# Second mixture of experts: products grouped by tile width, a 64-slot expert moved to third place, the last two experts added by one-hot products

## What was changed

The order of the visits is changed: rank 5, an expert of 64 slots, comes third, behind two wide ones. In a wide expert the products of two loads' weights are now issued as all of the 64-column form, then all of the 32-column form, instead of alternating by slice; both slots of the pair are released in the second part. The last two visits (6 and 7, counted from 0) are both added to the tokens by one-hot products now, visit 6 in the middle of the last down, and the six others are written to memory; the gather of the rows starts when these are written and the second weight slice of gate 7 has been used. The last six loads go to ring slots 2 to 7 instead of 0 to 5, and the buffers of the last expert's activations and rows move to other places.

```diff
@@ -89,6 +89,7 @@
 
 
 BIG = 5
+RANK = [0, 1, 5, 2, 3, 4, 6, 7]
 MRING = 10
 PARTS = ((0, 3), (3, 6), (6, 9), (9, 11))
 MLOADS = [(0, "gate", s) for s in range(4)]
@@ -108,7 +109,8 @@
 for _u in MORDER:
     for _j in range(3):
         MUSED[_u + (_j,)] = len(MUSED) + 1
-MPASSES = [len([u for u in range(96) if u % MRING == n]) for n in range(MRING)]
+MSLOT = [n % MRING for n in range(90)] + [2, 3, 4, 5, 6, 7]
+MPASSES = [MSLOT.count(n) for n in range(MRING)]
 assert len(MLOADS) == len(MNTH) == 96 and sorted(MORDER) == sorted({(x, k) for x, k, _ in MLOADS})
 
 
@@ -360,21 +362,21 @@
         aTA = reg(1312, FFE, 64)
         backm = reg(2048, 4, D)
         junk2 = reg(6144, D)
-        Gw2 = reg(20480, 2, 128)
+        Gw2 = [reg(20480, 2, 128), reg(31936, 2, 128)]
         xrow = reg(20736, 2, D)
         ys64 = reg(24320, 512)
         grow = reg(24832, D)
         XSm = reg(25856, KT, MROWS)
         glA = reg(31232, 704)
         sgA = reg(32256, 704)
-        GT2 = reg(32960, N)
+        GT2 = [reg(32960, N), reg(30976, N)]
         brow2 = xT[:, 0:4, :].rearrange("p a b -> p (a b)")
         ws = WS.rearrange("p a b -> p (a b)")
         mring = [reg(2048 + 3072 * n, 3072) if n < 6 else ws[:, 3072 * (n - 6):3072 * (n - 5)] for n in range(MRING)]
-        aTL = mring[6][:, 0:64 * FFE].rearrange("p (i s) -> p i s", i=FFE)
-        ysL = mring[7][:, 0:512]
+        aTL = reg(6144, FFE, 64)
+        ysL = reg(7168, 512)
         KW2 = small[:, 896:928].rearrange("p (q e) -> p q e", q=4)
-        kw2 = small[:, 928:932]
+        kw2 = [small[:, 928:932], small[:, 932:936]]
         SPAN = 288
         CAP64 = 64
         rows1 = nc.dram_tensor("expert_rows_m", (8 * SPAN, D), F32, kind="Internal").ap()
@@ -623,7 +625,7 @@
                 eng.wait_ge(S(f"back{j}"), 16 * n)
 
         def wide(x):
-            return x < BIG
+            return RANK[x] < BIG
 
         def sg_done(x):
             return sum(3 if wide(y) else 2 for y in range(x))
@@ -659,7 +661,7 @@
             def m_sweep():
 
                 def place(x):
-                    return sp.value_load(offs[0:1, 8 + x:9 + x], min_val=0, max_val=7) if x else 0
+                    return sp.value_load(offs[0:1, 8 + RANK[x]:9 + RANK[x]], min_val=0, max_val=7) if x else 0
 
                 def freed(x, kind, s):
                     if s < 3:
@@ -668,7 +670,7 @@
                         sp.wait_ge(S(f"m_{kind}"), x + 1)
 
                 for n, (x, kind, s) in enumerate(MLOADS):
-                    slot = n % MRING
+                    slot = MSLOT[n]
                     if n == 0:
                         sp.wait_ge(S("mm_free"), START["out1"] + 4)
                     if n in (6, 7, 8):
@@ -678,7 +680,7 @@
                     if s == 0:
                         e = place(x)
                     if n >= MRING:
-                        freed(*MLOADS[n - MRING])
+                        freed(*MLOADS[max(u for u in range(n) if MSLOT[u] == slot)])
                     src = m_weights(e, kind, s)
                     sp.dma_start(mring[slot][:, 0:src.shape[1]], src).then_inc(S(f"ring{slot}"), 16)
 
@@ -1163,8 +1165,8 @@
             def m_sweep():
 
                 def loaded(u):
-                    slot, n = MNTH[u] % MRING, MNTH[u] // MRING
-                    pe.wait_ge(S(f"ring{slot}"), 16 * (PASSES[slot] + n + 1))
+                    slot, n = MSLOT[MNTH[u]], MNTH[u]
+                    pe.wait_ge(S(f"ring{slot}"), 16 * (PASSES[slot] + MSLOT[0:n + 1].count(slot)))
                     return mring[slot]
 
                 def used(last, x, kind, s):
@@ -1172,31 +1174,52 @@
 
                 def gate_or_up(x, kind):
                     banks, xg = P[0:3] if kind == "gate" else P[3:6], XG2[:, x % 2]
-                    for s in range(4):
-                        w = loaded((x, kind, s))
-                        for k in range(2 * s, 2 * s + 2):
-                            wk_ = w[:, FF * (k % 2):FF * (k % 2) + FF]
-                            for h in range(2):
-                                for t in range(2):
-                                    c0 = 704 * t + 352 * h
-                                    last = mm(banks[h][64 * t:64 * t + 64, 0:352], xg[:, k, 0:64], wk_[:, c0:c0 + 352],
-                                              k == 0, k == KT - 1)
-                            if wide(x):
-                                last = narrow(banks[2], xg[:, k, 64:96], k, wk_)
-                        used(last, x, kind, s)
+                    for s0 in (0, 2):
+                        w = {}
+                        for s in (s0, s0 + 1):
+                            w[s] = loaded((x, kind, s))
+                            for k in (2 * s, 2 * s + 1):
+                                for h in range(2):
+                                    for t in range(2):
+                                        c0 = FF * (k % 2) + 704 * t + 352 * h
+                                        last = mm(banks[h][64 * t:64 * t + 64, 0:352], xg[:, k, 0:64],
+                                                  w[s][:, c0:c0 + 352], k == 0, k == KT - 1)
+                            if not wide(x):
+                                used(last, x, kind, s)
+                        for s in (s0, s0 + 1) if wide(x) else ():
+                            for k in (2 * s, 2 * s + 1):
+                                last = narrow(banks[2], xg[:, k, 64:96], k, w[s][:, FF * (k % 2):FF * (k % 2) + FF])
+                            used(last, x, kind, s)
+
+                def scatter(j, ys):
+                    for c in range(2):
+                        for h in range(2):
+                            hp = slice(64 * h, 64 * h + 64)
+                            last = mm(P[2 * c + h][:, :], GT2[j][hp, 128 * c:128 * c + 128], ys[hp, :], j == 0, j == 1)
+                    return last
 
                 def down(x):
                     aT = aTA if x < 7 else aTL
-                    for s, (i0, i1) in enumerate(PARTS):
-                        w = loaded((x, "down", s))
-                        for i in range(i0, i1):
-                            wi = w[:, D * (i - i0):D * (i - i0) + D]
-                            for t in range(2):
-                                last = mm(P[6][64 * t:64 * t + 64, :], aT[:, i, :], wi[:, 512 * t:512 * t + 512],
-                                          i == 0, i == FFE - 1)
-                            if wide(x):
-                                last = narrow_down(P[7], aTB[:, i, :], i, wi)
-                        used(last, x, "down", s)
+                    for s0 in (0, 2):
+                        w = {}
+                        for s in (s0, s0 + 1):
+                            w[s] = loaded((x, "down", s))
+                            for i in range(*PARTS[s]):
+                                for t in range(2):
+                                    c0 = D * (i - PARTS[s][0]) + 512 * t
+                                    last = mm(P[6][64 * t:64 * t + 64, :], aT[:, i, :], w[s][:, c0:c0 + 512],
+                                              i == 0, i == FFE - 1)
+                            if not wide(x):
+                                used(last, x, "down", s)
+                        for s in (s0, s0 + 1) if wide(x) else ():
+                            for i in range(*PARTS[s]):
+                                c0 = D * (i - PARTS[s][0])
+                                last = narrow_down(P[7], aTB[:, i, :], i, w[s][:, c0:c0 + D])
+                            used(last, x, "down", s)
+                        if x == 7 and s0 == 0:
+                            pe.wait_ge(S("m_ys"), ys_done(7))
+                            pe.wait_ge(S("m_act"), 8)
+                            scatter(0, ys64)
 
                 for x, kind in MORDER:
                     if kind == "gate":
@@ -1207,10 +1230,12 @@
                         wait(pe, "m_act", x)
                         gate_or_up(x, kind)
                         if x == 0:
-                            pe.wait_ge(S("one_hot"), 3)
+                            pe.wait_ge(S("one_hot"), 4)
                             b = job("gt1", 0)
-                            for c in range(2):
-                                last = turn(b[:, 128 * c:128 * c + 128], Gw2[:, c, :])
+                            for j in range(2):
+                                for c in range(2):
+                                    at = 256 * j + 128 * c
+                                    last = turn(b[:, at:at + 128], Gw2[j][:, c, :])
                             done(last)
                     else:
                         pe.wait_ge(S("m_at"), x + 1)
@@ -1220,14 +1245,9 @@
                             pe.wait_ge(S("mm_free"), START["gt1"] + 1)
                         down(x)
                 pe.wait_ge(S("m_ys"), ys_done(8))
-                pe.wait_ge(S("m_act"), 8)
                 assert START["last1"] == tick.n
                 tick.n += 1
-                for c in range(2):
```

(51 more changed lines are left out.)

## The program it belongs to

```python
def _swiglu(h, wg, wu, wd):
    return (jax.nn.silu(h @ wg) * (h @ wu)) @ wd

def _moe(h, router, wg, wu, wd):
    ...
    probs = jax.nn.softmax((hf @ router).astype(F32), axis=-1)
    top_p, top_i = lax.top_k(probs, TOP_K_2)
    top_p = top_p / jnp.sum(top_p, -1, keepdims=True)
    gates = jnp.sum(jax.nn.one_hot(top_i, N_EXPERTS_2, dtype=F32) * top_p[..., None], axis=1)
    out = jnp.zeros_like(hf)
    for e in range(N_EXPERTS_2):
        out = out + gates[:, e:e + 1] * _swiglu(hf, wg[e], wu[e], wd[e])
    return out.reshape(b, s, d)
...
            f = _moe(h, moe_router[i], moe_w_gate[i], moe_w_up[i], moe_w_down[i])
        h = _layer_norm(DN_ALPHA * h + f, ln2_g[l], ln2_b[l])
```

## Baseline

| | |
|---|---|
| time, median of 3 | 2831.24 us (2830.93 to 2832.09) |
| the profiled execution | 2827.09 us, span 2825.3 us |
| TensorE busy, whole span | 2619.2 us (93%) |
| VectorE / ScalarE / GpSimd busy | 866.6 / 521.4 / 370.0 us |
| moved by DMA | 720.64 MB, mean 255 GB/s |
| first expert product of this stage begins | about 2455 us |

### One profiled run, no edit

How to read it: one execution, slowest core, us unless ns; L and a number is a source line. 1 busy time by engine, 2 the same in 40 slices (tenths; PEclk the granted TensorE clock), 3 DMA queues, 4 the chain that set the end, 5 groups by cost and what they waited for, 6 DMA issues and landing times. The chain is left out here.

```text
span 2825.3 us, 38566 instructions
## 1 busy us (share of the span) xinstructions
PE 2619.2 (93%) x15501; PEld 1518.7 (54%) x15501; DVE 866.6 (31%) x1608; ACT 521.4 (18%) x1064; POOL 370.0 (13%) x487
## 2 busy tenths in 40 slices
PE   7999999998999999999898689999999999899995
PEld 4446766686333433334333268778887778622232
DVE  4666255212111111111111135541012546322124
ACT  2111122301212112111121031331002232200001
POOL 2010234100111111101111100211010021000000
PEclk9999999999999999999999899999999999899998
DMA  7334220337999999999999951236533211679997
GB/s 254 135 142 163 103 90 30 118 121 286 408 419 420 419 420 419 419 420 419 419 420 419 419 188 60 68 131 225 165 133 107 90 61 38 273 272 421 355 411 321
DMA packets 165400, 720.64 MB, mean 255 GB/s; under 512 B 13108, under 2 KB 42384, under 8 KB 103648
## 3 DMA queue, kind: packets, MB, share of 16 engines
q1 hardware_dynamic: 158576, 699.44, 62.6%
q0 software_dynamic: 6240, 18.50, 1.7%
q10 hardware_dynamic: 400, 0.15, 0.0%
HBM read 705.07 MB, written 12.98 MB: 254 GB/s over the span
## 5 line engine op out<-in xcount | busy, mean ns | idle before, releaser
L774 PE MATMUL P<-R 128*64 128x512 f32 (+12 forms) x7568 | 1051.3, 437 | 82.2 <-DMA R<-in_w_down 25.9
L774 PEld LDWEIGHTS P<-R 128*64 128x64 f32 (+5 forms) x7568 | 498.9, 145 | 599.1 <-issue 453.0
L774 PE MATMUL P<-R,WS 128*128 128x256 f32 (+2 forms) x1932 | 515.3, 430 | 11.3 <-DMA R<-in_moe_w_down 4.1
L2666 ACT ACTIVATE R<-P 128x512 f32<-128x512 f32 (+3 forms) x410 | 199.0, 490 | 1763.2 <-PE P L774 1422.3
L774 PE MATMUL P<-WS,R 128*32 128x256 f32 (+6 forms) x2776 | 464.8, 497 | 31.9 <-DMA WS<-in_w_down 12.7
L774 PEld LDWEIGHTS P<-R,WS 128*128 128x128 f32 (+1 forms) x1932 | 360.0, 190 | 150.4 <-issue 102.1
L774 PE MATMUL P<-xT,WS 128*128 128x256 f32 (+2 forms) x1728 | 400.2, 385 | 9.3 <-ACT xT L2666 3.5
L774 PEld LDWEIGHTS P<-xT,WS 128*128 128x128 f32 (+2 forms) x1728 | 317.5, 188 | 71.0 <-issue 21.1
L774 PEld LDWEIGHTS P<-WS,R 128*32 128x32 f32 (+3 forms) x2776 | 166.0, 134 | 288.0 <-issue 227.5
L1788 DVE TENSOR_TENSOR R<-P,R 128x512 f32<-128x512 f32 (+2 forms) x158 | 88.4, 573 | 575.8 <-PE P L774 480.4
L3216 POOL PARTITION_BROADCAST R<-R x180 | 120.6, 670 | 703.4 <-DVE R L1788 323.3
(11 more groups left out here) (210 smaller groups left out, 878.1 us busy)
## 6 DMA issues: line engine op xcount, KB each, us to landing
R<-in_w_gate_up SPq DMA_DIRECT2D x167, 1024.0 KB, 26.5
WS<-in_w_gate_up SPq DMA_DIRECT2D x89, 1024.0 KB, 26.6
R<-in_w_down SPq DMA_DIRECT2D x85, 1024.0 KB, 26.6
WS<-in_w_in SPq DMA_DIRECT2D x60, 1024.0 KB, 7.5
WS<-in_w_down SPq DMA_DIRECT2D x43, 1024.0 KB, 26.5
R<-in_moe_w_gate SPq DMA_DIRECT2D x24, 1408.0 KB, 12.0
WS<-in_w_mod SPq DMA_DIRECT2D x24, 1024.0 KB, 7.6
R<-in_moe_w_up SPq DMA_DIRECT2D x16, 1408.0 KB, 11.6
```

What stands on the lines that cost most here:

```text
L774: return nc.tensor.matmul(out, lhsT, rhs, start=start, stop=stop, skip_group_check=True)
L2666: return nc.scalar.activation(out, in_, f, **kw)
```

## Measured

The edit saved 0.62% of the run time.

The changed kernel takes 2815.11 us (median of 4, 2810.77 to 2815.91) against 2831.66 us of the kernel before (median of 4 on the same occasion). The medians differ by 16.6 us; the ratio of the runs is 0.9938, with a 95% interval of 0.9921 to 0.9955, which puts the gain between 12.7 and 22.4 us. The profiled execution has a span of 2813.3 us.

What follows compares the result with a forecast made beforehand. Second experts' stage: a run of matmuls bounds it to 2757 us, then weight loads, rows and gather set the end. Terms 7 + 12 - 5 + 4 = 18 us, nearly all on the path, gave 2813 us, range 2804 to 2823.

Steps and rivals of the forecast that it cites:

- Grouping shortens the products: Wide experts' products: grouping by tile width saves about 5 us per gate-and-up pair, an estimate.
- The loads restart sooner: Weight loads waiting for ring slots: first expert and second's gate free slots about 7 us earlier, so loads restart sooner.
- The gap in the loads closes: Stretch from 2615 to 2705 us at 361 GB/s: it loses 12 us against 418 GB/s, nearly all returned.
- The part given to the early 64-slot expert: Expert stage: an early expert using weights faster than they come, with shorter products, returns nearly all of 12 us.
- The end: Stage's end: the 2 MB gather inside the stream costs 5 us; after the last load about 4 us less remains.
- From the restart on the loads set the end: Expert stage after the loads restart: weight loads, not matmuls, set the end; fewer late 32-column products should gain nothing.

## Afterwards

### Why the prediction was right: the loads became the limit, by the grouping alone

The forecast was 2813 us, 18 us less than before; 2815.1 us was measured, and 15.9 us of the expert stage are accounted for. The main cause is the grouping of products by tile width. With that alone in the old kernel the stage went from 356.6 to 339.8 us and the whole kernel to 0.9938 of its time, as with the full change: the products got shorter, the ring slots came free sooner, the weight loads ran without a gap, and then the loads set the end.

- **Grouping shortens the products: right, smaller than said.** The prediction put about 5 us on the first expert's gate and up. It worked this out from the busy times of the forms, and these do fall by 5 us: 35.2 us before, 30.2 after without the two products of the next gate. But the busy times of the forms overlap: 35.2 us were counted in 33.08 us that passed, 30.2 in 29.62. What counts is the time that passed, and that fell by 3.46 us. The number of instructions is the same, 256; the changes of tile width fall from 32 to 8, so 0.144 us for each. The Trainium skill, page "TensorEngine Tiling (Array Packing)", section "Key Properties", says that changing the tiling mode drains TensorE; this pair of traces agrees with it in that each change costs time, and prices one change at 0.144 us.
- **The loads restart sooner: 7 us said, about 5 measured.** The two loads that had waited longest, for slots held by the first expert's down products, were issued 54.9 and 60.0 us after the first expert product before, and 51.9 and 53.5 us after: 3.0 and 6.4 us sooner. This is the term that was mis-sized, from the 5 us above.
- **The gap in the loads closes: 12 us said, about 13 measured.** The 90 us that had moved 361 GB/s now move 423; 90 x 62/423 = 13 us. A check on these two terms together: the products on the third weight load of down 6 (the down products of visit 6, the last but one) begin 330.93 us after the first expert product in the kernel before, and 312.75 us with grouping, the new order and the old end. That is 18.2 us, where 19 were said.
- **The part given to the early 64-slot expert was wrong.** This expert, without 32-column products, was moved to third place, and the prediction let grouping and order return the gap together. With the order undone and all else kept, the stage took 341.5 us against 340.7, so the order adds about 1 us to grouping. Alone in the old kernel it gave 7.1 us: the loads then ran at 423 GB/s, but the alternating products ran 294.72 us without a wait for them, and it was they that set the end.
- **The end: a net loss as counted, larger.** Said: 5 us lost to the gather inside the stream of weights, 4 us won behind the last load, a loss of 1. Measured: the products on the third load of down 6 begin 6.2 us later with the gather in the stream (312.75 to 318.96 us), and from there to the first addition of the residual it is 340.72 - 318.96 = 21.8 us against 356.60 - 330.93 = 25.7 before, 3.9 us won. Two kernels that both group and reorder, and differ only in the end with its slots and buffers, show a net loss of 2.1 us (338.65 and 340.72 us). Between two kernels whose products alternate, both in the new order, the new end won 4.6 us (349.5 to 344.9 us): there TensorE waited only 1.8 us for weights in the whole stage, so the gather inside the stream of weights could cost little.
- **From the restart on the loads set the end: right.** With the 32-column products of three later visits left out, 39.3 us of TensorE's busy time in the stage, the stage took 340.0 us; TensorE waited 59.4 us for weights instead of 20.8.

Sum: 18.2 - 6.2 + 3.9 = 15.9 us. That the forecast came within 2 us is in part luck: the restart brought 2 us less than said and the gather cost 1 us more, while the gap gave 1 us more, and the time of the whole kernel moves by some us with the start of the stage. Of the three parts of the change, grouping alone would have done: 2813.84 us, against 2815.11 us of all three, a difference inside the noise of either.

### What to carry to other kernels

Where weights come through a ring at nearly the rate at which the products use them, look for the stretch in which the transfers run below their full rate while TensorE shows no idle time (here 361 GB/s, against 423 later). There slots are held by products, and shortening these moves the end until the loads run without a gap, and no further: of 27.8 us that grouping alone took from TensorE's busy time, 16.8 reached the end. A transfer moved off the end into a stream that is already full isn't free: the 2 MB gather, 5 us by itself at 423 GB/s (an estimate), put the weights behind it 6.2 us back. The same move was a gain here only while TensorE set the pace. Two cures for one gap don't add up: 7.1 us for the order alone and 16.8 for grouping alone made 18.0 together. Measure each alone before keeping both.

Price a change by the time that passes, and not by the sum of busy times of several forms, which can overlap.

### What the runs showed of the hardware

- A change between 64-column and 32-column products cost 0.144 us on TensorE at a granted clock of 1.00, from 24 changes fewer in 256 instructions (33.08 to 29.62 us). Over the whole stage grouping alone made 210 changes fewer (42 in each of five wide experts) and took 27.8 us of busy time with the same 2466 instructions, 0.133 us for each.
- The weight loads held 423 to 424 GB/s for 90 us and more, and 419 GB/s from 2512 to 2790 us with rows and gather among them. The Trainium skill, page "DMA: Bandwidth & Descriptors", section "Where 436 GB/s comes from", puts the ceiling of the SBUF ports at 435 GB/s and says that between HBM and SBUF a lower limit of about 358 GB/s binds, half of what it gives for a stack with two cores. The 423 GB/s of these loads from HBM, by one core, lie above that limit and below the ceiling; here the measurement decides.
- The expert stage began between 2454.69 and 2462.37 us in the profiled executions, though no product ahead of it is changed. The full change with the visits in order of rank began at 2454.86 us, like the kernel before, so the later start does not come with the change. In the changed kernel part of it is a dip of the granted clock (the column behind the last bracket) in an earlier stretch, to about half of full speed, that the kernel before does not show there, though in the 4 us ahead of it TensorE had been busy 1.9 us in both. The changed kernel, then the kernel before:

```profile
2321.51:2325.51 4.00, 3.88 (x14) 1.72 (x15) 1.74 (x4) 2.96 (x4) 0.00 (x0) 0.63 0.00 0
2325.51:2329.51 4.00, 4.00 (x14) 3.44 (x14) 3.86 (x5) 0.00 (x0) 1.78 (x1) 0.52 0.90 275
```

```profile
2319.33:2323.33 4.00, 3.59 (x20) 2.00 (x21) 2.24 (x4) 2.96 (x4) 0.00 (x0) 1.00 0.07 4
2323.33:2327.33 4.00, 4.00 (x21) 3.50 (x20) 3.83 (x5) 0.00 (x0) 1.78 (x1) 1.00 0.96 338
```

Levels of 1.00 and about 0.5 are 2.4 and 1.2 GHz. Ahead of the first dip, at 2156 us, the changed kernel was 0.6 us late; behind a longer one there it was 2.2 us late, and at the first expert product, behind this one too, 3.9 us. So a kernel whose gain is a few us is better read from the length of the changed stage than from one span.
